# An expert's last down unit multiplied inside the next expert's first step, in a one-core decoder trunk with eight experts

## What was changed

Between two experts the last down unit of the earlier one is no longer its closing unit. It is placed fifth in the next expert's first step: after the two gate and the two up units and before the turning. The weights in device memory are laid out in that order. The first expert therefore has 41 units, each later one 42 of which the fifth is the earlier expert's, and after the last expert its held-back unit closes the pass. Banks 0 and 1 are now complete one place later, so the copies y_first and y_second wait for that fifth unit and stand behind the splitting of the sixth and seventh units (k = 5 and 6); TensorE waits for the copies before the first down unit of the new expert instead of right after the turning. The units of the stash are the four before the first expert's end as counted in the new order.

```diff
         def early_load(u, early):
-            i = RING * u[0] + u[1] - (moe + PER_FFN - STASH) if early else -1
-            return i if i >= 0 else None
+            i = RING * u[0] + u[1] - (moe + PER_FFN - 1 - STASH) if early else -1
+            return i if 0 <= i < STASH else None
...
+        def expert_units(p, e, first):
+
+            return (moe_unit(p, e, 0), 4) if first else (moe_unit(p, e, -1), 5)
...
@@ sync: loads into the stash and the ring @@
-                n = moe + PER_FFN - STASH + i
+                n = moe + PER_FFN - 1 - STASH + i
...
-                if k < RING - STASH:
+                if k < RING - 1 - STASH or k == RING - 1:
...
@@ scalar: step, and y_first @@
                 if first:
                     split_hi(act, plus(u0, 3))
-                    if before is not None:
-                        y_first(*before)
                     split_hi(act, plus(u0, 4))
                     hidden_silu(j, sems[0], sems[1], nb, bank, u0)
                     split_hi(act, plus(u0, 5))
+                    if before is not None:
+                        split_hi(act, plus(u0, 6))
+                        y_first(*before)
                     return (j, par, sems[1], sems[2], dst, src)
...
-                wait_used(act, moe_unit(p, e + 1, 0), 1)
+                wait_used(act, moe_unit(p, e + 1, 4), 1)
...
@@ vector: step, and y_second @@
                 if first:
                     split_lo(dve, plus(u0, 3))
-                    if before is not None:
-                        y_second(*before)
                     split_lo(dve, plus(u0, 4))
                     hidden_mul(j, sems[0], sems[1], nb, bank, plus(u0, 2))
                     split_lo(dve, plus(u0, 5))
+                    if before is not None:
+                        split_lo(dve, plus(u0, 6))
+                        y_second(*before)
                     return late
...
-                wait_used(dve, moe_unit(p, e + 1, 0), 1)
+                wait_used(dve, moe_unit(p, e + 1, 4), 1)
...
@@ scalar and vector: expert @@
-                    u0 = moe_unit(p, e, 0)
+                    u0, second = expert_units(p, e, first)
                     j0 = E * STEPS * p + STEPS * e
                     if not (first and p == 0):
-                        for k in range(SPLIT):
+                        for k in range(0 if first else 1, SPLIT):
                             split_hi(act, plus(u0, k))
...
@@ tensor: expert @@
                     step(j0, 0, u0, True, False, E * p + e + XT["gather"])
                     if first and p == 0:
                         pe.wait_ge(s_over, 1)
+                    if not first:
+                        down(1, 0, plus(u0, 4), False, True)
                     turn_hidden(j0, False)
-                    if not first:
-                        pe.wait_ge(s_y0, (E - 1) * p + e)
-                        pe.wait_ge(s_y1, (E - 1) * p + e)
                     for j in range(1, STEPS):
                         between = None
+                        if not first and j == 1:
+                            between = rows_copied
...
                     wait_step(pe, m_htl, j0 + STEPS)
-                    down(0, 0, plus(u0, PER_FFN - 2), False)
-                    down(1, 0, plus(u0, PER_FFN - 1), False, True)
+                    down(0, 0, plus(u0, second + 6 * (STEPS - 1)), False)
 
                 expert(0, True)
                 with pe.Fori(1, E - 1) as e:
                     expert(e, False)
                 expert(E - 1, False, True)
+                down(1, 0, moe_unit(p, E, -1), False, True)
...
@@ layout of the weights @@
+    held = []
     for e in range(E):
-        parts += swiglu(v["moe_w_gu"][0, e], v["moe_w_down"][0, e])
+        expert = swiglu(v["moe_w_gu"][0, e], v["moe_w_down"][0, e])
+        parts += expert[0:2] + held + expert[2:-1] + [expert[-1][0:1]]
+        held = [expert[-1][1:2]]
+    parts += held
```

More of the change, by code:

```diff
@@ L787, in expert @@
                     for j in range(1, STEPS):
-                        step(j0 + j, j % 2, plus(u0, 6 * j - 2), False, False,
+                        step(j0 + j, j % 2, plus(u0, second + 6 * (j - 1)), False, False,
                              last=E * p + e + 1 if j == STEPS - 1 and not final else None,
@@ L1574, in expert, with rows_copied @@
                 def expert(e, first, final=False):
-                    u0 = moe_unit(p, e, 0)
+                    u0, second = expert_units(p, e, first)
                     j0 = E * STEPS * p + STEPS * e
+                    def rows_copied():
+                        pe.wait_ge(s_y0, (E - 1) * p + e)
+                        pe.wait_ge(s_y1, (E - 1) * p + e)
                     step(j0, 0, u0, True, False, E * p + e + XT["gather"])
```

## What the kernel has to compute

```python
def swiglu(h, w_gu, w_down):
    gu = h @ w_gu                                   # (1024, 2*3584)
    return (jax.nn.silu(gu[..., :D_FF]) * gu[..., D_FF:]) @ w_down

def moe_swiglu(h, w_router, w_gu, w_down):
    top_vals, top_idx = lax.top_k(h @ w_router, TOP_K)
    top_w = jax.nn.softmax(top_vals, axis=-1)
    gates = jnp.sum(jax.nn.one_hot(top_idx, N_EXPERTS) * top_w[..., None], axis=-2)
    out = jnp.zeros_like(h)
    for e in range(N_EXPERTS):
        out = out + swiglu(h, w_gu[e], w_down[e]) * gates[..., e:e + 1]
    return out
```

## Where the time went without the edit

| | |
|---|---|
| median of 3 runs | 1644.67 us (1643.29 to 1646.05) |
| the profiled execution | 1643.12 us, span 1641.3 us |
| PE busy | 1570.4 us, 96% |
| PEld busy | 1325.2 us, 81% |
| DVE busy | 1286.3 us, 78% |
| ACT busy | 1086.3 us, 66% |
| weights streamed and all else by DMA | 465.04 MB, mean 283 GB/s |

### Its profile

How to read it: one execution, slowest core, us unless ns; L and a number is a source line. 1 busy time by engine, 2 the same in 40 slices (tenths; PEclk the granted TensorE clock), 3 DMA queues, 4 the chain that set the end, 5 groups by cost and what they waited for, 6 DMA issues and landing times.

```text
span 1641.3 us, 22020 instructions
## 1 busy us (share of the span) xinstructions
PE 1570.4 (96%) x7716; PEld 1325.2 (81%) x7716; DVE 1286.3 (78%) x1500; ACT 1086.3 (66%) x1408; POOL 55.3 (3%) x91
## 2 busy tenths in 40 slices
PE   7999999998989996999999999999999999999996
PEld 7898888887988884788888888888888887887884
DVE  5955445455797755799899999999999999999996
ACT  5555444445566644678778778778778777778773
POOL 1100000000000000003000000000000000000100
PEclk9999999999999997999999999999999999999998
DMA  9535454553420436697999999999999999999992
GB/s 376 189 146 190 172 190 179 215 194 141 166 93 26 180 116 244 243 380 272 371 380 376 372 378 377 372 376 371 376 378 368 375 381 361 374 395 358 411 394 81
DMA packets 66732, 465.04 MB, mean 283 GB/s; under 512 B 7392, under 2 KB 7536, under 8 KB 12528
## 3 DMA queue, kind: packets, MB, share of 16 engines
q1 hardware_dynamic: 62160, 447.98, 71.2%
q0 software_dynamic: 4240, 15.21, 2.5%
q10 hardware_dynamic: 272, 1.05, 0.2%
HBM read 458.44 MB, written 5.78 MB: 283 GB/s over the span
## 4 chain that ended last, share of the span: by engine, by line
PE 56%; issue 35%; DVE 6%; POOL 1%; ACT 1%; DMA 0%; POOLq 0%; DVEq 0%; ACTq 0%
PE ps L314 53%; DVE buf_b L1062 3%; PE ps L1438 1%; DVE w_lo L298 1%; PE ps L1271 1%; POOL stat L405 0%; PE ps L1546 0%; POOL row L375 0%; DVE buf_c L971 0%; POOL stat L402 0%; ACT w_hi L291 0%; DMA buf_c<-x_rows,slot_row 0%; DVE buf_b L933 0%; PE ps L1504 0%; PE ps L1538 0%
## 5 line engine op out<-in xcount | busy, mean ns | idle before, releaser
L298 DVE TENSOR_TENSOR w_lo<-raw,w_hi 128x1024 fp32r<-128x1024 f32 x838 | 982.4, 1220 | 202.0 <-ACT w_hi L291 201.3
L291 ACT ACTIVATE w_hi<-raw 128x1024 fp32r<-128x1024 f32 x838 | 842.4, 1056 | 323.2 <-PE ps L314 315.3
L314 PE MATMUL ps<-w_hi,xt_hi 128*128 128x512 f32 x1552 | 614.1, 396 | 2.1 <-DVE xt_lo L1160 1.6
L314 PE MATMUL ps<-w_lo,xt_hi 128*128 128x512 f32 x1552 | 606.5, 391 | 0.0
L314 PE MATMUL ps<-w_hi,xt_lo 128*128 128x512 f32 x1552 | 605.1, 390 | 0.0
L314 PEld LDWEIGHTS ps<-w_hi,xt_hi 128*128 128x128 f32 x1552 | 292.0, 188 | 63.4 <-issue 5.2
L314 PEld LDWEIGHTS ps<-w_lo,xt_hi 128*128 128x128 f32 x1552 | 291.8, 188 | 62.4
L314 PEld LDWEIGHTS ps<-w_hi,xt_lo 128*128 128x128 f32 x1552 | 292.3, 188 | 58.6
L314 PE MATMUL ps<-w_hi,hn_hi 128*128 128x512 f32 (+1 forms) x304 | 117.4, 386 | 3.1 <-DVE hn_lo L839 1.7
L314 PE MATMUL ps<-w_lo,hn_hi 128*128 128x512 f32 (+1 forms) x304 | 116.6, 384 | 0.0
L314 PE MATMUL ps<-w_hi,hn_lo 128*128 128x512 f32 (+1 forms) x304 | 116.6, 383 | 0.0
(11 more groups left out here) (221 smaller groups left out, 1016.5 us busy)
## 6 DMA issues: line engine op xcount, KB each, us to landing
raw<-stream SPq DMA_DIRECT2D x419, 1024.0 KB, 7.0
row<-rows POOLq DMA_DIRECT2D x10, 512.0 KB, 4.8
y_rows<-buf_b POOLq DMA_DIRECT2D x7, 512.0 KB, 9.1
buf_b<-mem SPq DMA_DIRECT2D x2, 1024.0 KB, 6.1
res<-x SPq DMA_DIRECT2D x1, 1024.0 KB, 17.7
buf_a<-stream SPq DMA_DIRECT2D x1, 1024.0 KB, 6.9
buf_v<-stream SPq DMA_DIRECT2D x1, 1024.0 KB, 8.9
buf_b<-stream SPq DMA_DIRECT2D x1, 1024.0 KB, 4.8
```

Source lines behind the costliest of these rows:

```text
L291: nc.scalar.activation(w_hi[:, r % SPLIT, o], source(u, early)[:, o], ACT.Copy).then_inc(s_hi, 1)
L298: ins = nc.vector.tensor_tensor(w_lo[:, r % SPLIT, o], source(u, early)[:, o], w_hi[:, r % SPLIT, o].bitcast(F32), ALU.subtract)
L314: mm = nc.tensor.matmul(out_ap, lhs, rhs, start=start and i == 0, stop=stop and i == 2)
```

## Expected

In the expert stage TensorE sets the pace, VectorE close behind; 1.06 us less 0.5 us, taken as 0.6 us in each of seven experts, gives 4.2 us and so 1640.4 us, range 1637.4 to 1643.6 us.

## Measured

The kernel needs nearly the same time, 0.25% less.

The kernel after takes 1640.33 us (median), the one before 1644.67 us: ratio 0.9975 with a 95% interval of 0.9969 to 0.9982, so 3.0 to 5.1 us less. The profiled execution has a span of 1636.7 us, 4.6 us under the 1641.3 us of before.

A forecast was written before the change was run, and what follows sets the result against it.

The forecast's parts named there:

- The hole: TensorE's first turning in seven later experts: 1.06 us wait for VectorE's product, covered by a unit, up to 7.4 us removed.
- The part given back: After the covered product, VectorE's late low parts of sixth (0.3 us) and eighth unit (0.2 us) lose 0.5 us per expert.
- The eighth unit's 0.2 us: VectorE's row behind the product, with the moved 0.6 us copy: eighth unit ready 920.5 us, wanted about then, 0.2 us lost.
- The last expert: Expert stage: weight stream and stash have nothing else that ends a wait; no separate size given for the last expert.
- The way to the other side: VectorE, pushed back by the copy, stays late past the second step: 1.4 us lost per expert, 1647 us; slower given 0.04.

## Review

### Why the prediction was right on the time, and which term of its sum was missing

**The hole: right.** The prediction read a hole of 1.06 us in TensorE's work at the first turning of seven experts, VectorE's product of 0.75 us with its signals, and expected a unit of 2.72 us in front of the turning to cover it. Measured by the time from the first turning to the second, the hole was 1.05 us (15.15 against 14.10 us without a wait), and it is gone: the transposes now start 0.23 us after the last matmul, where the profile showed 0.85 us of idle time before them. This is the main cause of the gain. With the held-back unit placed behind the turning and everything else of the change kept, the 0.85 us returned and the kernel took 1645.07 us, at a ratio of 1.0000 to the kernel before.

**The part given back: right in sum, its two terms the other way round.** The prediction put 0.3 us per expert down to the sixth unit's low part, split only after the product, and 0.2 us to the eighth's, pushed back by the moved copy of the result; 0.5 us together. The trace shows 0.50 us: 0.27 to 0.30 us went when the copy was taken off VectorE, so that much is the eighth unit's, and 0.20 to 0.23 us is the sixth's. That the sum came out is partly luck. The eighth unit's 0.2 us was not worked out: by the prediction's own figures it was ready at 920.5 us and wanted at 920.5 us (914.65 us and two units of 2.72 us are 920.1 us, with the 0.3 us already lost 920.4 us). It starts only 0.12 us late, and the other 0.15 us lies in the matmuls behind the wait, the first of which follows after 0.34 us instead of 0.23 us; the prediction had no such term. And the terms, 1.06 less 0.5 us, give 3.9 us for seven experts, near the 3.83 us measured; the forecast took 0.6 us for each and so 4.2 us.

With the sixth unit split ahead of the product, in VectorE's idle 1.99 us, all of the 0.50 us went and the kernel took 1636.29 us, 4.0 us under the changed kernel.

VectorE can't take the ready unit on its own while the product waits. In the changed kernel it sits idle for 1.99 us in front of the product, and ScalarE finishes the first half of the sixth unit's high part some 0.3 us into that time and the second half 0.7 us before its end. The Trainium skill, "TensorE: Matmul & The Clock Gate", section "Architectural detail: the array is 16× 32×32, not 1× 128×128", says that ScalarE's and VectorE's queues are strictly first in, first out; by that rule the order in the program decides what the idle time is used for, and the trace agrees: with the split placed ahead of the product it ran from 906.79 us on, after an idle time of 0.36 us in place of the 1.99 us.

**The last expert: missed.** The prediction held that nothing else in the stage would end a wait. But the copies of a result, which now come four units later, also release GpSimd's write of that result and its last gather, and VectorE's first sum over the rows waits for that gather. In the last expert VectorE idled 1.40 us for it, and TensorE lost 0.48 us (17.08 to 17.56 us for one step). With both copies on ScalarE the gather was no longer waited for, and the step took 17.09 us again. So the change is worth 3.83 - 0.48 = 3.35 us by the trace, where the prediction had 4.2 us. The measured 3.0 to 5.1 us hold both. The two profiled runs differ by more, 4.6 us, because of small differences that no run ties to the change: above all, steps whose order is unchanged ran at 16.79 us instead of 16.82 us, 0.9 us in all. The predicted median of 1640.4 us thus owes some of its closeness to 1640.33 us to chance.

**The way to the other side: did not happen.** The prediction's rival was that VectorE, pushed back by the copy, does not catch up within the second step, at 1.4 us per expert. It catches up within the second step: the steps behind it last as long as those of an expert whose first turning has no lateness in it. What the doubt was about is real in kind, though. With the product done twice in the same place the kernel took 1644.14 us, the whole gain gone with 0.66 us more of VectorE's work per expert, while the transposes still waited for nothing.

**What the busy totals say.** The busy totals of PE, 1570.4 and 1570.7 us, show neither the gain nor its missing half. The Trainium skill, "Perfetto Trace Analysis", section "Identifying the Most-Contended Engine", calls matmul busy time a poor measure of how near TensorE is to its limit, because matmuls are pipelined; the trace agrees, with 96% in both kernels. The share of the weight loads doesn't tell the two apart here either (81% in both). It was the distance from turning to turning that did.

### What to carry to other kernels

Covering a wait with independent work pays the hole less what the engine that made the hole now does late: write down that engine's row of work from the covered instruction on, with the times at which each result is wanted, as here 0.2 and 0.3 us of 1.05 us. Count the matmuls behind a wait as slower too: a unit that started 0.12 us late lost 0.27 us here. If the engine idles in front of the covered instruction, put what is wanted next into that idle time in the same edit; here this was worth as much as the change itself. And when a result is completed later, follow every reader of it to the end, the slow ones (a write to memory and a gather) too.

### What the runs showed of the hardware that was not expected

The same step of six units lasts 16.82 us or 16.79 us, within one kernel. Before, the steps ran at 16.82 us, but for one of 16.79 us in the last expert. The kernel after ran at 16.79 to 16.80 us from its first expert on and at 16.82 us in the last two steps; with the held-back unit behind the turning the first expert had 16.79 to 16.80 us and the others 16.81 to 16.83 us, again but for one. The difference lies in one place: from the last matmul in front of a turning to the 14th behind it there are 3.65 us in the shorter steps and 3.67 us in the longer ones, while the 58 spacings after that sum to 13.15 us in every such step of all six kernels. The granted clock is 1.00 in all these stretches, so the rows don't show why. Over the stage it makes 0.9 us, a quarter of the effect studied here.

A wait in a stream of matmuls cost more here than the lateness of the matmul that waited. At the turning shown the eighth unit of the changed kernel started 0.12 us late, its second matmul followed after 0.34 us and the next ones after 0.235 us, where an undisturbed stream has 0.227 us, and the unit lost 0.28 us (0.25 to 0.29 us in the seven experts).
